# Attention units of a two-layer hybrid backbone step: score, softmax and value steps put in another order on four engines, with the convolution taps dealt out anew

## The chip, the cores and the metric

The program runs on one core of a Trainium2 chip. The metric is the device time of one execution in microseconds (us). All arithmetic is in 32-bit floats.

## The reference

Two layers with shared structure work on 128 context tokens and 256 latent tokens, 384 rows in all, model width 1024. Each layer is

```python
h = rms_norm(x, n1) * (1.0 + sc1) + sh1
proj = h @ w_in
q, k, v, u = jnp.split(proj, [Q_W, Q_W + KV_W, Q_W + 2 * KV_W], axis=-1)
...
attn = block_attention(q, k_all, v_all)
conv = conv_module(u, dw_w, dw_b, ln_g, ln_b)
x = x + g1 * (jnp.concatenate([attn, conv], axis=-1) @ w_out)
h2 = rms_norm(x, n2) * (1.0 + sc2) + sh2
x = x + g2 * grouped_moe(h2, w_router, b_router, wg, wu, wd)
```

The attention has 8 query heads on 2 key heads of 64 columns. Context rows see the 128 context keys; latent rows see 128 cached and 256 latent keys in one softmax. The convolution is a depthwise one of 31 taps over 512 channels, followed by a layer norm and a SiLU. The mixture has 16 experts with 512 hidden columns, two of which each token uses. `sh1` to `g2` are six rows of 1024 that a product of a conditioning vector with `w_mod` gives.

## The kernel before

**Weights.** All weights stream through `big`, a ring of 2 MB slots. Six are free at all times; two more (slots 6 and 7) hold the normalized rows, the transposed rows and shift and scale outside of the expert part, and join the ring for the experts. SyncE issues every load in a fixed order and waits before each for `slot_used` of the slot, which TensorE's last matmul on its old content signals. So loads run ahead of the work until the ring is full, and then follow it.

**Order of a layer.** TensorE transposes the rows, projects them, then computes attention and, in `vector` and `unit_fill`, the conditioning rows as filler; then the output projection (`project_out`, L1720 to L1737), the router and the experts (`expert`, L1847). VectorE computes the convolution taps (`taps`, L1129, one instruction of 128x384 for each channel block and tap), rope, the row maxima, the reciprocal sums and the layer norm. ScalarE computes exponentials and takes results out of PSUM. GpSimd scales the probabilities. Each engine has its own list of instructions, written by hand, and the engines meet at semaphores.

**The attention units.** The unit of attention is `u = 3 * j + t`, head pair `j` (0 to 3) and tile of 128 rows `t` (0 to 2), 12 units in a layer. A unit of `t = 0` (context rows) has one chunk of 128 keys, the others have three, so that their tiles are 128x768 for both key heads against 128x256. One unit is this chain:

- `scores(u)` (TensorE, L1650) writes two PSUM banks, 3 and 4 for even units, 5 and 6 for odd ones;
- `score_max(u)` (VectorE, L1220) gives the negated row maxima;
- `softmax(u)` (ScalarE, L870) writes the exponentials into `prob` and the row sums, then signals `exp_done`;
- `inverse_sum(u)` (VectorE, L1227) gives the reciprocals;
- `share(u)` (GpSimd, L621) multiplies them into `prob` and signals `prob_ready`;
- `prob_transposed(u)` (TensorE, L1659) transposes 128x128 blocks into PSUM banks 1 and 2;
- `take_probT(u)` (ScalarE, L880) copies them to `probT`;
- `weighted_values(u)` (TensorE, L1665) multiplies with the values into bank 7. After each third unit `take_attention` (ScalarE, L885) takes bank 7.

On VectorE, `UNIT_TAPS[u]` taps go into unit `u`, 26 in all (80 more come before rope and 18 within it). Taps alternate between two channel blocks up to the tenth of these 26; the last 16 are all on one block, each on the result of the one before. On TensorE, `UNIT_FILL[u]` pieces of `unit_fill` (L1521) go into unit `u`, 16 in all: two groups of eight matmuls with 2 columns stationary and 512 moving. VectorE takes the first group with `mod_take(l, 8)` (L1027 and L1032), which the second group waits for, and the second with `mod_take(l, 9)`. `conv_back` (L1679) transposes the finished convolution into banks 3, 4 and 5.

Before the change, TensorE's loop runs `i` from 0 to 13 and puts three units into one turn: it waits for `exp_done` of unit `i` and computes `scores(i + 2)`, then `weighted_values(i - 2)`, then `prob_transposed(i - 1)`, then the filler. VectorE's turn `u` is the maximum of unit `u + 1`, the reciprocal of unit `u`, then the taps. `prob` has three buffers and `probT` one.

Of the kernel before, what the change touches and what calls it, by code (L numbers as in the profile page):

```python
# [5 lines left out]
ALU = mybir.AluOpType  # L6
# [6 lines left out]
P = 128  # L13
# [122 lines left out]
EARLY_TAPS, ROPE_TAPS, BETWEEN_TAPS, LATE_TAPS = 80, 6, 0, 0  # L136
UNIT_TAPS = [2, 2, 3, 3, 2, 3, 3, 2, 3, 3, 0, 0]
assert sorted(CONV_ORDER) == [(m, n) for m in range(CM) for n in range(TAPS)]
# [71 lines left out]

UNIT_FILL = [1, 1, 2, 2, 1, 1, 2, 1, 2, 2, 1, 0, 0, 0]
assert sum(UNIT_FILL[:6]) == KD and sum(UNIT_FILL) == 2 * KD
assert EARLY_TAPS + TILES * ROPE_TAPS + sum(UNIT_TAPS) == CM * TAPS
# [26 lines left out]
def build(nc, x_prompt, x_sample, cache_k, cache_v, c, c_ctx, w_mod, b_mod, norm1_g, norm2_g, w_in, q_norm_g,  # L240
# [6 lines left out]
    with ExitStack() as ctx:  # L247
# [66 lines left out]

        prob = scr[:, 0:6 * 384].rearrange("p (b g n) -> p b g n", b=3, g=KV_HEADS)
        probT = scr[:, 6 * 384:8 * 384].rearrange("p (g n) -> p g n", g=KV_HEADS)
        part = qk[:, 0:2, 0:SEG]
# [239 lines left out]
        def _(pool):  # L557
# [25 lines left out]
            for l in range(LAYERS):  # L583
# [37 lines left out]
                def share(u):  # L621

                    n = P * len(KEY_CHUNKS[u % TILES])
                    p_ = prob[:, u % 3, :, 0:n]
                    pool.wait_ge(rinv_ready, l * UNITS + u + 1)
                    g.tensor_tensor(p_, p_, stats(RI + 2 * (u % 3), 2).unsqueeze(2).broadcast_to([P, 2, n]), ALU.mult)\  # L626
                        .then_inc(prob_ready, 1)
# [115 lines left out]
        def _(act):  # L743
# [40 lines left out]
            for l in range(LAYERS):  # L784
# [85 lines left out]
                def softmax(u):  # L870

                    n = P * len(KEY_CHUNKS[u % TILES])
                    act.wait_ge(nmax, l * UNITS + u + 1)
                    for g_ in range(KV_HEADS):
                        at = 2 * (u % 2) + g_
                        ins = a.activation(prob[:, u % 3, g_, 0:n], ps[:, SCORE_BANK[u % 2] + g_, 0:n], ACT.Exp,
                                           bias=stats(NM + at), accum_out=stats(RS + at))
                    ins.then_inc(exp_done, 1)

                def take_probT(u):  # L880
                    n = P * len(KEY_CHUNKS[u % TILES])
                    act.wait_ge(t_ps, l * UNITS + u + 1)
                    a.copy(probT[:, :, 0:n], ps[:, 1:3, 0:n]).then_inc(probT_ready, 1)

# [5 lines left out]
                softmax(0)  # L890
                for i in range(UNITS + 2):
                    if i + 1 < UNITS:
                        softmax(i + 1)
                    if i >= 4 and i % TILES == 1:
                        take_attention(i // TILES - 1)
                    if 1 <= i <= UNITS:
                        take_probT(i - 1)
                for t in range(TILES):
# [94 lines left out]
        def _(dve):  # L993
# [79 lines left out]
            for l in range(LAYERS):  # L1073
# [153 lines left out]
                def inverse_sum(u):  # L1227

                    dve.wait_ge(exp_done, l * UNITS + u + 1)
                    v.reciprocal(stats(RI + 2 * (u % 3), 2), stats(RS + 2 * (u % 2), 2)).then_inc(rinv_ready, 1)  # L1230

# [21 lines left out]
                for u in range(UNITS):  # L1253
                    if 0 < u < UNITS - 1:
                        score_max(u + 1)
                    inverse_sum(u)
                    if u == 6:
                        mod_take(l, 8)
                    taps(UNIT_TAPS[u])
                mod_take(l, 9)  # L1260
                for t in range(TILES):
# [228 lines left out]
        def _(pe):  # L1490
# [78 lines left out]
            for l in range(LAYERS):  # L1569
# [89 lines left out]
                def prob_transposed(u):  # L1659
                    for g_ in range(KV_HEADS):  # L1660
                        for n in range(len(KEY_CHUNKS[u % TILES])):
                            mm = pe.transpose(ps[:, 1 + g_, n * P:(n + 1) * P], prob[:, u % 3, g_, n * P:(n + 1) * P], ident)  # L1662
                    mm.then_inc(t_ps, 1)

                def weighted_values(u):  # L1665
# [5 lines left out]
                    for n, c_ in enumerate(ks):  # L1671
                        for g_ in range(KV_HEADS):
                            mm = pe.matmul(ps[g_ * HD:(g_ + 1) * HD, 7, (TILES - 1 - t) * P:(TILES - t) * P],  # L1673
                                           vall[:, c_, g_ * HD:(g_ + 1) * HD], probT[:, g_, n * P:(n + 1) * P],
                                           start=(n == 0), stop=(n == len(ks) - 1))
# [313 lines left out]
```

## Time and profile before

| | us |
|---|---|
| runs of the kernel | 1082.48, 1089.15, 1089.2; median 1089.15 |
| the profiled execution | 1082.48, span 1080.7 |
| TensorE busy | 931.5 |
| VectorE busy | 416.1 |
| TensorE clock granted, mean | 0.941 of 2.4 GHz |
| attention units of layer 0 | 135.18 to 179.50 |
| attention units of layer 1 | 654.53 to 699.85 |

The span is the profiler's time from the first to the last instruction; the execution's own time is 1.8 us longer. Durations below are of that one execution. In the timelines a row that merges several instructions has their number at its end (x3), the time at which the first starts and how long it is until the last ends; a 32-bit matmul leaves two records, a transpose one. Because work is pipelined, the next instruction can start before the duration in the row has passed.

### The profile page before, as it was taken

The page shows a single profiled execution, that of the slowest core. Times are in us where ns is not written, and L with a number is a line of the kernel's source. Part 1 is how long each engine was busy: PE and PEld are TensorE (multiplying, and loading weights), DVE is VectorE, ACT ScalarE, POOL GpSimd, SP SyncE. Part 2 cuts the span into 40 slices and gives each one's busy share as a digit, 9 for nine tenths or more (in the row PEclk, how much of TensorE's full clock was granted, in tenths as well). Part 3 has the DMA queues.
Part 4 walks back from the last instruction along what each step waited for, and adds up shares of the span by engine and source line. Part 5 has one row for each costly group of instructions (what it writes and reads, how often), then busy time and mean ns, then how long its engine had stood idle before and what let it go on. Part 6 is the DMA issues. An engine that isn't in the chain of part 4 may idle for free. (4 is left out here: it accounts for less than half of the span.)

```text
span 1080.7 us, 12311 instructions
## 1 busy us (share of the span) xinstructions
PE 931.5 (86%) x4788; PEld 439.6 (41%) x4788; DVE 416.1 (39%) x876; ACT 152.8 (14%) x342; POOL 141.8 (13%) x200
## 2 busy tenths in 40 slices
PE   3799999986998989987699988999589988989786
PEld 2655534453333333333256543445433333333232
DVE  0179896156111110111445998814620111110107
ACT  1100254120000000000121014502000000000011
POOL 1100345111100000000221024511110000000010
PEclk9899999988999999998899998999599998999999
DMA  9937996289999997999960368526876999999942
GB/s 337 383 129 291 274 270 267 88 296 377 422 420 423 426 409 280 426 425 420 366 240 25 146 204 279 196 78 228 345 278 238 421 420 429 424 419 427 419 139 78
DMA packets 64699, 328.59 MB, mean 304 GB/s; under 512 B 7577, under 2 KB 10313, under 8 KB 48213
## 3 DMA queue, kind: packets, MB, share of 16 engines
q1 hardware_dynamic: 44352, 277.89, 65.4%
q0 software_dynamic: 9072, 27.89, 7.0%
q10 hardware_dynamic: 11172, 21.42, 6.0%
q8 instruction: 67, 1.10, 0.4%
q14 instruction: 36, 0.29, 0.1%
HBM read 305.88 MB, written 21.30 MB: 303 GB/s over the span
## 5 line engine op out<-in xcount | busy, mean ns | idle before, releaser
L1815 PE MATMUL ps<-big 128*64 128x512 f32 x1024 | 239.8, 620 | 33.9 <-DMA big<-in_w_up_dram 16.6
L1831 PE MATMUL ps<-big,scr 128*64 128x512 f32 x624 | 148.9, 617 | 5.6 <-DVE scr L1451 4.3
L1146 DVE SCALAR_TENSOR_TENSOR scr<-scr,convw 128x384 f32<-128x384 f32 x240 | 151.3, 683 | 2.1
L1500 PE MATMUL ps<-big 128*128 128x384 f32 (+2 forms) x448 | 147.5, 492 | 5.1 <-ACT big L806 5.1
L1815 PEld LDWEIGHTS ps<-big 128*64 128x64 f32 x1024 | 79.2, 142 | 170.1 <-issue 158.6
L1464 DVE TENSOR_TENSOR scr<-ps,scr 128x256 f32<-128x256 f32 x32 | 13.6, 424 | 272.0 <-ACT scr L975 272.0
L1500 PEld LDWEIGHTS ps<-big 128*128 128x128 f32 x448 | 85.9, 193 | 64.4 <-issue 24.3
L1734 PE MATMUL ps<-big 128*128 128x512 f32 x192 | 84.7, 596 | 3.9 <-ACT big L845 2.7
L1831 PEld LDWEIGHTS ps<-big,scr 128*64 128x64 f32 x624 | 49.6, 142 | 91.5 <-issue 90.5
L1516 PE MATMUL ps<-big,cs_rep 128*32 128x256 f32 x640 | 47.4, 451 | 14.2 <-DMA big<-in_w_mod_dram 14.2
L1815 PE MATMUL ps<-big,scr 128*64 128x512 f32 x224 | 53.0, 629 | 5.9 <-DVE scr L1440 5.9
L975 ACT ACTIVATE scr<-ps 128x256 f32<-128x256 f32 x32 | 12.3, 383 | 317.4 <-PE ps L1815 317.3
L1734 PEld LDWEIGHTS ps<-big 128*128 128x128 f32 x192 | 35.7, 190 | 46.4 <-issue 41.1
L668 POOL DMA_INDIRECT scr<-h_rows,slot_tok x16 | 15.4, 962 | 287.2 <-PE ps L1799 251.2
L1431 DVE COPY big<-ps 128x512 f32<-128x512 f32 x32 | 20.6, 685 | 50.7 <-PE ps L1799 50.7
L626 POOL TENSOR_TENSOR scr<-scr,stat 128x768 f32<-128x768 f32 (+1 forms) x24 | 33.0, 1378 | 41.7 <-DVE stat L1230 41.7
L1516 PEld LDWEIGHTS ps<-big,cs_rep 128*32 128x32 f32 x640 | 21.8, 127 | 33.4 <-issue 22.4
L925 ACT COPY scr<-ps 128x512 f32<-128x512 f32 x32 | 18.7, 586 | 114.5 <-PE ps L1831 114.5
L1799 PE MATMUL ps<-table_sb,scr 128*128 128x128 f32 x128 | 20.1, 305 | 16.8 <-DMA scr<-h_rows,slot_tok 16.8
L1824 PE MATMUL ps<-table_sb,scr 128*128 128x128 f32 x78 | 18.3, 317 | 17.2 <-DVE scr L1447 9.8
L1534 PE MATMUL ps<-big,cs_rep 128*2 128x512 f32 x64 | 32.0, 608 | 0.0
L1815 PEld LDWEIGHTS ps<-big,scr 128*64 128x64 f32 x224 | 16.3, 143 | 37.4 <-issue 30.6
(231 smaller groups left out, 800.9 us busy)
## 6 DMA issues: line engine op xcount, KB each, us to landing
big<-in_w_gate_dram SPq DMA_DIRECT2D x32, 2048.0 KB, 19.2
big<-in_w_up_dram SPq DMA_DIRECT2D x32, 2048.0 KB, 24.2
big<-in_w_down_dram SPq DMA_DIRECT2D x32, 2048.0 KB, 21.4
big<-in_w_mod_dram SPq DMA_DIRECT2D x23, 2048.0 KB, 15.5
big<-in_w_in_dram SPq DMA_DIRECT2D x6, 2048.0 KB, 23.8
expert_rows<-scr ACTq DMA_DIRECT2D x68, 128.0 KB, 8.5
expert_rows<-x ACTq DMA_DIRECT2D x1, 7168.0 KB, 42.5
big<-in_w_out_dram SPq DMA_DIRECT2D x8, 512.0 KB, 18.4
```

Source lines behind the costliest of these rows:

```text
L626: g.tensor_tensor(p_, p_, stats(RI + 2 * (u % 3), 2).unsqueeze(2).broadcast_to([P, 2, n]), ALU.mult)\
L925: a.copy(ybuf[:, j, :], ps[:, YB + j, :]).then_inc(y_taken, 1)
L1146: v.scalar_tensor_tensor(out, span, w, out, ALU.mult, ALU.add).then_inc(conv_step[m], 1)
L1431: ins = v.tensor_copy(hT[i % 2][:, 4 * b:4 * b + 4, :].rearrange("p k n -> p (k n)"), ps[:, XT + b, :])
L1500: mm = pe.matmul(out, stationary(k), moving(k), start=(k == 0), stop=(k == n - 1))
L1516: mm = pe.matmul(ps[lane * LP:(lane + 1) * LP, mod_bank(l, j), 0:LW], cs_rep[:, k, :], w[:, lane * LW:(lane + 1) * LW], start=(k == 0), st ...
L1534: mm = pe.matmul(ps[0:2, mod_bank(l, c), :], cs_rep[:, k, 0:2], slot_k(slot_of(n), b - a)[:, k - a, (c - 8) * SEG:(c - 7) * SEG], start=(k ...
L1734: mm = pe.matmul(ps[:, out_bank(t, n), :], hT[t][:, k, :], slot_w(s)[:, k, :], start=(k == 0), stop=(k == KD - 1))
L1799: mm = pe.transpose(ps[:, XT + m // 4, m % 4 * P:(m % 4 + 1) * P], xs[:, i % 2, m::KD], ident)
L1815: mm = pe.matmul(ps[b * TT:(b + 1) * TT, bank, :].rearrange("p (m n) -> p m n", m=2), tokens(k), w[:, :, k, b * HF:(b + 1) * HF], start=(k ...
L1824: mm = pe.transpose(ps[:, bank, m * P:(m + 1) * P], rows[:, m:HF:2], ident)
L1831: mm = pe.matmul(ps[b * TT:(b + 1) * TT, bank, :], src[:, k % 2 * P + k // 2 * TT:k % 2 * P + (k // 2 + 1) * TT], w[:, k, b * SEG:(b + 1) ...
```

## The change

It concerns only the attention units. TensorE's turn `u` now begins with a wait for `prob_ready` of unit `u` and `prob_transposed(u)`; `scores(u + 2)` and `weighted_values(u - 1)` come behind it. VectorE's turn has the maximum of unit `u + 1`, then the taps, then the reciprocal of unit `u`. The taps of the units and the filler are dealt out anew. `prob` and `probT` have two buffers each. ScalarE's turn is the exponentials of unit `u + 1`, then the copy of unit `u`.

```diff
-UNIT_TAPS = [2, 2, 3, 3, 2, 3, 3, 2, 3, 3, 0, 0]
+UNIT_TAPS = [1, 4, 4, 1, 4, 4, 1, 4, 3, 0, 0, 0]
...
-UNIT_FILL = [1, 1, 2, 2, 1, 1, 2, 1, 2, 2, 1, 0, 0, 0]
+UNIT_FILL = [1, 2, 2, 1, 2, 2, 1, 2, 2, 1, 0, 0]
...
-        prob = scr[:, 0:6 * 384].rearrange("p (b g n) -> p b g n", b=3, g=KV_HEADS)
-        probT = scr[:, 6 * 384:8 * 384].rearrange("p (g n) -> p g n", g=KV_HEADS)
+        prob, probT = (scr[:, n * 4 * 384:(n + 1) * 4 * 384].rearrange("p (b g n) -> p b g n", b=2, g=KV_HEADS)
+                       for n in range(2))
...
                 softmax(0)
-                for i in range(UNITS + 2):
-                    if i + 1 < UNITS:
-                        softmax(i + 1)
-                    if i >= 4 and i % TILES == 1:
-                        take_attention(i // TILES - 1)
-                    if 1 <= i <= UNITS:
-                        take_probT(i - 1)
+                for u in range(UNITS):
+                    if u + 1 < UNITS:
+                        softmax(u + 1)
+                    take_probT(u)
+                    if u and u % TILES == 0:
+                        take_attention(u // TILES - 1)
+                take_attention(PAIRS - 1)
...
                 for u in range(UNITS):
-                    if 0 < u < UNITS - 1:
-                        score_max(u + 1)
+                    if u == 5:
+                        mod_take(l, 8)
+                    if u:
+                        if u + 1 < UNITS:
+                            score_max(u + 1)
+                    taps(UNIT_TAPS[u])
                     inverse_sum(u)
-                    if u == 6:
-                        mod_take(l, 8)
-                    taps(UNIT_TAPS[u])
-                mod_take(l, 9)
+                    if u == 10:
+                        mod_take(l, 9)
...
-                for i in range(UNITS + 2):
-                    if i + 2 < UNITS:
-                        pe.wait_ge(exp_done, l * UNITS + i + 1)
-                        scores(i + 2)
-                    if i >= 2:
-                        weighted_values(i - 2)
-                    if 1 <= i <= UNITS:
-                        pe.wait_ge(prob_ready, l * UNITS + i)
-                        if i == 1:
-                            pe.wait_ge(mod_taken, taken_at(l, 3))
-                        prob_transposed(i - 1)
-                    unit_fill(l, i)
-                    if i == UNITS - 1:
+                for u in range(UNITS):
+                    pe.wait_ge(prob_ready, l * UNITS + u + 1)
+                    if u == 0:
+                        pe.wait_ge(mod_taken, taken_at(l, 3))
+                    else:
+                        pe.wait_ge(probT_ready, l * UNITS + u)
+                    prob_transposed(u)
+                    if u + 2 < UNITS:
+                        scores(u + 2)
+                    if u:
+                        weighted_values(u - 1)
+                    unit_fill(l, u)
+                    if u == UNITS - 2:
                         conv_back(0)
                         conv_back(1)
-                    if i == UNITS:
-                        conv_back(2)
+                conv_back(2)
+                weighted_values(UNITS - 1)
```

The first place is TensorE at the start of the units of layer 0, the instructions as the program has them. Before: L1655 is `scores`, L1534 the filler, L1662 `prob_transposed`, L1673 `weighted_values`; the first row is the scores of unit 0, the second those of units 1 and 2.

```order
L1655 MATMUL ps<-scr 128x128 x2
L1655 MATMUL ps<-scr 128x384 x4
L1534 MATMUL ps<-big,cs_rep 2x512
L1655 MATMUL ps<-scr 128x128 x2
L1662 MATMUL ps<-table_sb,scr 128x128 x2
L1534 MATMUL ps<-big,cs_rep 2x512
L1655 MATMUL ps<-scr 128x384 x2
L1673 MATMUL ps<-scr 64x128 x2
L1662 MATMUL ps<-table_sb,scr 128x128 x6
L1534 MATMUL ps<-big,cs_rep 2x512 x2
```

With the change the same lines are three higher (L1658, L1537, L1665, L1676).

```order
L1658 MATMUL ps<-scr 128x128 x2
L1658 MATMUL ps<-scr 128x384 x2
L1665 MATMUL ps<-table_sb,scr 128x128 x2
L1658 MATMUL ps<-scr 128x384 x2
L1537 MATMUL ps<-big,cs_rep 2x512
L1665 MATMUL ps<-table_sb,scr 128x128 x6
L1658 MATMUL ps<-scr 128x128 x2
L1676 MATMUL ps<-scr 64x128 x2
L1537 MATMUL ps<-big,cs_rep 2x512 x2
L1665 MATMUL ps<-table_sb,scr 128x128 x6
L1658 MATMUL ps<-scr 128x384 x2
L1676 MATMUL ps<-scr 64x128 x6
```

The scores of unit 2 stood ahead of the transposes of unit 0 and now stand behind them; so it is in every unit.

The second place is VectorE from the first maximum of layer 0 on. Before: L1224 is `score_max`, L1230 `inverse_sum`, L1146 the taps.

```order
L1224 TENSOR_REDUCE stat<-ps 128x2 x2
L1230 RECIPROCAL stat<-stat 128x2
L1146 SCALAR_TENSOR_TENSOR scr<-scr,convw 128x384 x2
L1224 TENSOR_REDUCE stat<-ps 128x2
L1230 RECIPROCAL stat<-stat 128x2
L1146 SCALAR_TENSOR_TENSOR scr<-scr,convw 128x384 x2
L1224 TENSOR_REDUCE stat<-ps 128x2
```

With the change L1231 is `inverse_sum`.

```order
L1224 TENSOR_REDUCE stat<-ps 128x2 x2
L1146 SCALAR_TENSOR_TENSOR scr<-scr,convw 128x384
L1231 RECIPROCAL stat<-stat 128x2
L1224 TENSOR_REDUCE stat<-ps 128x2
L1146 SCALAR_TENSOR_TENSOR scr<-scr,convw 128x384 x4
L1231 RECIPROCAL stat<-stat 128x2
L1224 TENSOR_REDUCE stat<-ps 128x2
```

The taps have moved from behind the reciprocal to ahead of it, and between the maximum of the next unit and the reciprocal of this one.

## Rows read from the trace of the kernel before

**Rows 1.** The page: TensorE's busy time.
```profile
PE 931.5 (86%) x4788; PEld 439.6 (41%) x4788; DVE 416.1 (39%) x876; ACT 152.8 (14%) x342; POOL 141.8 (13%) x200
```

**Rows 2.** Busy time of the engines by stretches; granted clock, DMA share, GB/s.
```profile
core 0: us, PE busy (x) PEld busy (x) DVE busy (x) ACT busy (x) POOL busy (x), PEclk, DMA share, GB/s
135.00:140.00 5.00, 3.40 (x18) 1.32 (x14) 3.14 (x6) 3.21 (x9) 0.89 (x1) 0.82 1.05 278
...
165.00:170.00 5.00, 5.00 (x31) 2.02 (x30) 4.86 (x8) 2.70 (x9) 2.34 (x2) 1.00 1.03 406
...
180.00:185.00 5.00, 5.00 (x13) 2.29 (x12) 3.33 (x5) 2.06 (x3) 3.16 (x4) 1.00 0.16 57
...
655.00:660.00 5.00, 3.13 (x14) 0.85 (x12) 3.53 (x7) 3.21 (x9) 0.90 (x1) 0.84 1.07 238
...
705.00:710.00 5.00, 5.00 (x13) 2.21 (x12) 0.00 (x0) 0.00 (x0) 0.27 (x1) 1.00 0.00 0
```

**Rows 3.** Timeline of layer 0, start of the units: first scores, reciprocal and share.
```profile
start us, us, engine line op out<-in xcount [idle before <-releaser]
135.18 1.90 PE L1655 MATMUL ps<-scr 64*128 64x128 f32 x8
...
138.66 0.17 DVE L1230 RECIPROCAL stat<-stat 128x2 f32<-128x2 f32 x1 [0.57 <-ACT scr L876]
...
138.92 0.89 POOL L626 TENSOR_TENSOR scr<-scr,stat 128x256 f32<-128x256 f32 x1 [4.61 <-DVE stat L1230]
```

**Rows 4.** Timeline of layer 0, end of the units: values, attention copy, output projection.
```profile
178.09 0.88 PE L1673 MATMUL ps<-scr 128*64 128x128 f32 x12 [0.45 <-ACT scr L883]
...
179.02 0.48 ACT L888 COPY big<-ps 128x384 f32<-128x384 f32 x1 [0.98 <-PE ps L1673]
...
179.55 10.57 PE L1734 MATMUL ps<-big 128*128 128x512 f32 x24 [0.58 <-ACT big L888]
```

**Rows 5.** Timeline of layer 0, units in the steady state.
```profile
146.25 0.92 PE L1655 MATMUL ps<-scr 64*128 64x384 f32 x4
...
147.09 0.88 PE L1673 MATMUL ps<-scr 128*64 128x128 f32 x12
...
147.38 0.94 DVE L1224 TENSOR_REDUCE stat<-ps 128x2 f32<-128x768 f32 x1
...
147.90 0.87 PE L1662 MATMUL ps<-table_sb,scr 128*128 128x128 f32 x6
148.25 0.15 DVE L1230 RECIPROCAL stat<-stat 128x2 f32<-128x2 f32 x1
...
148.70 1.88 PE L1534 MATMUL ps<-big,cs_rep 128*2 128x512 f32 x4
...
150.51 0.49 PE L1655 MATMUL ps<-scr 64*128 64x128 f32 x4
...
151.74 0.44 PE L1662 MATMUL ps<-table_sb,scr 128*128 128x128 f32 x2
...
164.11 0.41 DVE L1224 TENSOR_REDUCE stat<-ps 128x2 f32<-128x256 f32 x1
```

**Rows 6.** Timeline of GpSimd: a small share and a large one, both without taps beside them.
```profile
157.87 0.60 POOL L626 TENSOR_TENSOR scr<-scr,stat 128x256 f32<-128x256 f32 x1 [1.36 <-DVE stat L1230]
...
171.52 1.47 POOL L626 TENSOR_TENSOR scr<-scr,stat 128x768 f32<-128x768 f32 x1 [2.09 <-DVE stat L1230]
```

**Rows 7.** Timeline of VectorE: taps of one block, of two in turn, beside a share.
```profile
62.28 10.43 DVE L1146 SCALAR_TENSOR_TENSOR scr<-scr,convw 128x384 f32<-128x384 f32 x16
...
109.15 3.26 DVE L1146 SCALAR_TENSOR_TENSOR scr<-scr,convw 128x384 f32<-128x384 f32 x6
...
151.19 2.33 DVE L1146 SCALAR_TENSOR_TENSOR scr<-scr,convw 128x384 f32<-128x384 f32 x2
```

**Rows 8.** Timeline of VectorE: the first of the two instructions of `mod_take(0, 8)`.
```profile
157.70 0.66 DVE L1027 TENSOR_TENSOR big<-ps,big 2x512 f32<-2x512 f32 x1
```

**Rows 9.** Timeline of TensorE in layer 1: filler, small scores and transposes, one after the other.
```profile
658.88 1.77 PE L1534 MATMUL ps<-big,cs_rep 128*2 128x512 f32 x2
660.59 0.80 PE L1655 MATMUL ps<-scr 64*128 64x128 f32 x4
661.32 0.69 PE L1662 MATMUL ps<-table_sb,scr 128*128 128x128 f32 x2
```

More of the change, by code:

```diff
@@ L208, in taken_at @@
     return l * len(TAKES) + TAKES.index(j) + 1
-UNIT_FILL = [1, 1, 2, 2, 1, 1, 2, 1, 2, 2, 1, 0, 0, 0]
-assert sum(UNIT_FILL[:6]) == KD and sum(UNIT_FILL) == 2 * KD
+UNIT_FILL = [1, 2, 2, 1, 2, 2, 1, 2, 2, 1, 0, 0]
+assert sum(UNIT_FILL[:5]) == KD and sum(UNIT_FILL) == 2 * KD
 assert EARLY_TAPS + TILES * ROPE_TAPS + sum(UNIT_TAPS) == CM * TAPS
@@ L623, in share @@
                     n = P * len(KEY_CHUNKS[u % TILES])
-                    p_ = prob[:, u % 3, :, 0:n]
+                    p_ = prob[:, u % 2, :, 0:n]
                     pool.wait_ge(rinv_ready, l * UNITS + u + 1)
-                    g.tensor_tensor(p_, p_, stats(RI + 2 * (u % 3), 2).unsqueeze(2).broadcast_to([P, 2, n]), ALU.mult)\
+                    g.tensor_tensor(p_, p_, stats(RI + 2 * (u % 2), 2).unsqueeze(2).broadcast_to([P, 2, n]), ALU.mult)\
                         .then_inc(prob_ready, 1)
@@ L875, in softmax @@
                         at = 2 * (u % 2) + g_
-                        ins = a.activation(prob[:, u % 3, g_, 0:n], ps[:, SCORE_BANK[u % 2] + g_, 0:n], ACT.Exp,
+                        ins = a.activation(prob[:, u % 2, g_, 0:n], ps[:, SCORE_BANK[u % 2] + g_, 0:n], ACT.Exp,
                                            bias=stats(NM + at), accum_out=stats(RS + at))
@@ L882, in take_probT @@
                     act.wait_ge(t_ps, l * UNITS + u + 1)
-                    a.copy(probT[:, :, 0:n], ps[:, 1:3, 0:n]).then_inc(probT_ready, 1)
+                    a.copy(probT[:, u % 2, :, 0:n], ps[:, 1:3, 0:n]).then_inc(probT_ready, 1)
                 def take_attention(j):
@@ L1227, in inverse_sum @@
                 def inverse_sum(u):
+                    at = 2 * (u % 2)
                     dve.wait_ge(exp_done, l * UNITS + u + 1)
-                    v.reciprocal(stats(RI + 2 * (u % 3), 2), stats(RS + 2 * (u % 2), 2)).then_inc(rinv_ready, 1)
+                    v.reciprocal(stats(RI + at, 2), stats(RS + at, 2)).then_inc(rinv_ready, 1)
                 def ln_stats(t):
@@ L1661, in prob_transposed @@
                         for n in range(len(KEY_CHUNKS[u % TILES])):
-                            mm = pe.transpose(ps[:, 1 + g_, n * P:(n + 1) * P], prob[:, u % 3, g_, n * P:(n + 1) * P], ident)
+                            mm = pe.transpose(ps[:, 1 + g_, n * P:(n + 1) * P], prob[:, u % 2, g_, n * P:(n + 1) * P], ident)
                     mm.then_inc(t_ps, 1)
@@ L1673, in weighted_values @@
                             mm = pe.matmul(ps[g_ * HD:(g_ + 1) * HD, 7, (TILES - 1 - t) * P:(TILES - t) * P],
-                                           vall[:, c_, g_ * HD:(g_ + 1) * HD], probT[:, g_, n * P:(n + 1) * P],
+                                           vall[:, c_, g_ * HD:(g_ + 1) * HD], probT[:, u % 2, g_, n * P:(n + 1) * P],
                                            start=(n == 0), stop=(n == len(ks) - 1))
```

## The prediction

> **What bounds the kernel now.** I read the page first, for which engine is busy: TensorE, 931.5 of 1080.7 us [rows 1]. Since that is an average over stages, I then took the table by stretches, and in it the stage that the change touches. In the middle of the attention units TensorE is busy 5.00 of 5.00 us and VectorE 4.86 [rows 2]. So no chain of waits sets the pace there; three units in one turn keep both engines fed, and it is their own work that takes the time. The units of layer 0 take from the first scores at 135.18 to the last attention copy at 179.02 + 0.48 = 179.50, that is 44.3 us [rows 3, 4]. In layer 1 they take 45.3 us by the same two instructions (654.53 to 699.85, in the table above).
>
> Next: is the end of that stage on the path? The output projection starts 0.05 us after that copy and waited for it [rows 4]. Then the loads: at 165 to 170 us the DMA engines are busy at 406 GB/s, but at 180 to 185 us they are down to 57, and at 705 to 710 us, at the same point of layer 1, to 0 [rows 2]. The ring is full and its next slots come free only when TensorE has done its work behind the units. A later end of the units thus moves projection, slot releases and the experts' loads alike; nothing is there to take it up. What a unit stage grows by, I count in full.
>
> **What the change makes of a unit.** Now `scores(u + 2)` stand behind `prob_transposed(u)`, which waits for `share(u)`, which waits for `inverse_sum(u)`, which stands behind the taps of unit u. And the next thing on VectorE is the maximum of unit u + 2, which waits for those scores; behind it are queued the taps of unit u + 1 and its reciprocal. So there is a ring over three engines, with one turn per unit, in which every step waits for the one before:
>
> reciprocal, share, transposes, scores, maximum, taps, reciprocal of the next unit.
>
> Its steps, each from its start to the start of the next:
> - reciprocal to share: 138.92 - 138.66 = 0.26 [rows 3].
> - share: 0.60 small, 1.47 large [rows 6]. Before, a large one ran beside taps, and two taps then took 2.33 us [rows 7]. In the ring no taps run beside a share, so I take the undisturbed times of both.
> - end of the share to the transposes: in the trace TensorE always comes later than the share, so no row has this. Nearest are 0.03 us from ScalarE to VectorE (no more than a handover) and, from the scores, 147.38 - (146.25 + 0.92) = 0.21 [rows 5]. I take 0.1; the ends move the sum by 1 us a layer.
> - transposes: six to the next work 0.80 (148.70 - 147.90); two 0.36, the row's 0.44 less the same overlap [rows 5].
> - scores to maximum: 1.13 large (147.38 - 146.25); small 0.49 + 0.21 = 0.70 [rows 5].
> - maximum to the next on VectorE: 0.87 large (148.25 - 147.38), 0.33 small (0.41 less the same overlap) [rows 5].
> - taps: 10.43 / 16 = 0.65 each in one block, where each waits for the one before, 3.26 / 6 = 0.54 with two blocks in turn [rows 7].
>
> The turn from unit u to u + 1, without taps, holds the large or small form of each:
> - t = 0 (small share and transposes, large scores): 0.26 + 0.60 + 0.1 + 0.36 + 1.13 + 0.87 = 3.32
> - t = 1 (large, but scores of a t = 0 unit): 0.26 + 1.47 + 0.1 + 0.80 + 0.70 + 0.33 = 3.66
> - t = 2 (all large): 0.26 + 1.47 + 0.1 + 0.80 + 1.13 + 0.87 = 4.63
>
> Units 0 to 9 have such a turn: 4 x 3.32 + 3 x 3.66 + 3 x 4.63 = 38.2. Between them lie the taps of units 1 to 9, 25 in number: 9 x 0.54 + 16 x 0.65 = 15.3. The single tap of unit 0 lies ahead of the first reciprocal, which still waits for ScalarE (0.57 idle [rows 3]): about nothing.
>
> `mod_take(l, 8)` now stands ahead of the maximum of unit 6 and so inside the ring: two instructions of 0.66 [rows 8], 1.3. It also waits for the last filler of its group, which TensorE issues behind the scores of unit 6 and the values of unit 3: from the scores on 0.42 + 0.36 + 2 x 0.86 (TensorE's steps [rows 5]: the filler is half of 148.70 to 150.51) + 0.2 = 2.7, against 0.70 that the maximum itself waits, so 2.0 more. Together 3.4 (1.3 if that wait were hidden).
>
> Start: 138.66 - 135.18 = 3.5, as before [rows 3]. End, from the reciprocal of unit 10: its share is over after 0.26 + 1.47 = 1.73; meanwhile `mod_take(l, 9)` delays the reciprocal of unit 11 by 1.3, so that share 11 follows at once, to 3.2. Six transposes of unit 10, two matmuls' worth of values (0.36) and the eight of `conv_back` (about 1.0) are done at 1.83 + 0.80 + 0.36 + 1.0 = 4.0; then 0.80 + 0.1 for the transposes of unit 11, 0.80 for its copy, 0.9 for the values and 0.5 for the attention copy with its handover [rows 4]: 7.1.
>
> Sum of a layer at full clock: 3.5 + 38.2 + 15.3 + 3.4 + 7.1 = 67.5 us, against 44.3. So +23.2 a layer, +46.4 in all (the 1.0 us by which layer 1 is slower already stays in its start).
>
> The rest costs nothing: the second buffer of `probT` ends a wait that a later share would now outlast; of `prob` two are enough, since the exponentials of unit u + 2 come behind the transposes of u anyway. GpSimd's four stores behind share 1 lie in a turn of over 5 us. SyncE's loads that wait for the filler's slots come later by up to 20 us, into stretches in which the DMA engines idle [rows 2].
>
> **TensorE's clock.** In three turns TensorE's own steps are 0.36 + 2 x 0.80 transposes, 2 x 0.84 + 0.42 scores (147.09 - 146.25 and the small one), 2 x 0.81 + 0.36 values, 5 x 0.86 filler: 10.3 us, in a ring of 3.32 + 3.66 + 4.63 + 9 x 0.6 = 17.0. It will be 60% busy, with a gap in every turn. Two stretches of before have that share: 135 to 140 us with 3.40 of 5 busy at a granted clock of 0.82, and 655 to 660 with 3.13 at 0.84 [rows 2]. In the second the filler at 658.88 us ran with the clock at its lower level, 1.2 GHz. What that costs: the filler 660.59 - 658.88 = 1.71 instead of 0.86 to 0.9; small scores 0.73 instead of 0.42; two transposes 0.61 instead of 0.36 (0.69 less its overlap) [rows 9]. Six transposes then grow by about 0.48. Large scores have no row at that level: they lie between the 0.31 of the small ones and three times it; I take 0.64. In the ring lie transposes and scores: 0.89, 0.79 and 1.12 a turn, in ten turns 9.3. The 16 fillers grow by 13 in all, mostly beside taps. Were the clock low throughout, a layer would cost up to 9.3 + 13 = 22 more; at full clock throughout, 0. By the two stretches it is low for a part; I take 6 a layer, +12, a little over a quarter of that bound.
>
> The Trainium skill (TensorE: Matmul & The Clock Gate, "Why this matters for your kernels") warns of idle gaps between bursts of matmuls, after which the clock goes back to its half level; by that rule, the new ring, with a gap in each turn, costs more than its waits. The trace agrees: clock 0.84 where TensorE was busy for 3.13 of 5 us [rows 2].
>
> The profiled execution took 1082.48 us: 1082.5 + 46.4 + 12 = 1140.9. It is the fastest of the three runs; their median is 6.7 higher. Without knowing which the changed kernel will resemble, I add half: 1144 us.
>
> **Rivals.**
> - *The clock stays full.* For it: at 165 to 170 us, and at 180 to 185, it is 1.00; against it the two stretches above. 1082.5 + 46.4 + 3.3 = 1132 us.
> - *The clock is low nearly throughout*, since once low, TensorE's work is stretched, but gaps remain: 1082.5 + 46.4 + 2 x 20 + 3.3 = 1172 us.
> - *Separating taps and shares wins* (the other side). VectorE at 4.86 of 5 us is as much the bound as TensorE, and two taps beside a large share cost 2.33 instead of 1.1 to 1.3 us. Eight large shares a layer, two layers, 1.0 each: -16, so 1082.5 - 16 + 3.3 = 1070 us. This decides only if the ring's waits stay hidden under the engines' work, that is if a turn of t = 1 or 2 takes no more than the some 3.6 us of now; the handovers alone with their share, transposes and scores are 3.7 and 4.6 without a tap. The Trainium skill (SBUF — State Buffer, "Who interferes with whom") has it that GpSimd and VectorE take turns on a shared port for a whole instruction; the trace agrees in kind (2.33 against 1.3 us), and that rule speaks for this rival.
> - *The loads take it up.* If the experts were waiting for their weights anyway, later units would cost nothing: 1083 to 1089 us. For it: the DMA engines are busy to about 180 us. Against it: 57 and 0 GB/s right behind the units [rows 2].
>
> **How the numbers follow.** Forecast 0.62 (own range 1134 to 1160); full clock 0.20; low throughout 0.10; loads take it up 0.03; separation wins 0.02; something else, slower, 0.03. A run of this kernel can be told from another by about 1%. Slower by over 1%: 0.62 + 0.20 + 0.10 + 0.03 = 0.95; within 1% 0.03; faster 0.02. The range 1126 to 1168 holds the first two cases and the nearer part of the third.
>
> **What would show it.** VectorE idle before L1224, put down to the scores (L1658), 2.3 to 3.8 us in each of units 2 to 11; GpSimd idle before its share for the taps' time; TensorE's wait before L1665 put down to L626 (the share). Units of about 67 to 74 us from the first scores to the attention copy, in both layers, TensorE around 60% busy in them, clock below 1.00 in several stretches of 5 us. Taps at 0.54 and 0.65 with large shares at 1.47 throughout. From the copy to the end, the same time as before within a few us. Wrong would be: units near 44 us (no ring), or units near 68 us and a total near 1089 (taken up by loads), or 88 us (the clock).

## The result and the profile after

The changed kernel takes 1146.62 us (median of four runs, 1140.95 to 1148.07) against 1087.04 us of the kernel before in the runs beside it (four, 1082.48 to 1089.2). The ratio is 1.0544, 95% interval 1.0491 to 1.0599: slower. The forecast was 1144 us.

The profiled execution took 1149.91 us, with a span of 1148.1. The page of it, busy time by engine, answers to [rows 1]; then the waits in the units of layer 0, longest first in total (engine, line, who was waited for: total us, times, longest):

```profile
PE 956.9 (83%) x4788; PEld 444.9 (39%) x4788; DVE 400.4 (35%) x876; ACT 153.9 (13%) x342; POOL 137.6 (12%) x200
```

```profile
POOL scr L626 <- DVE stat L1231: 51.9, 12, 10.6
PEld ps L1665 <- POOL scr L626: 32.9, 12, 7.5
ACT scr L883 <- PE ps L1665: 30.0, 12, 4.9
DVE stat L1224 <- PE ps L1658: 29.4, 10, 4.8
```

The same instructions are executed in the same numbers, and VectorE is even busy for 16 us less. What is new are the waits, and they close a ring: the share waits for the reciprocal (L1231), the transposes (L1665) for the share, the maximum (L1224) for the scores (L1658), which stand behind the transposes. Each comes about once a unit. Before, in the units of layer 0, the maximum waited for its scores for 0.9 us in all:

```profile
DVE stat L1224 <- PE ps L1655: 0.9, 2, 0.7
```

One turn of the ring, from the reciprocal of unit 3 to that of unit 4, in the timeline of layer 0:

```profile
157.90 0.16 DVE L1231 RECIPROCAL stat<-stat 128x2 f32<-128x2 f32 x1
158.14 0.62 POOL L626 TENSOR_TENSOR scr<-scr,stat 128x256 f32<-128x256 f32 x1 [3.46 <-DVE stat L1231]
159.00 0.44 PE L1665 MATMUL ps<-table_sb,scr 128*128 128x128 f32 x2
159.36 0.92 PE L1658 MATMUL ps<-scr 64*128 64x384 f32 x4
160.33 0.96 DVE L1224 TENSOR_REDUCE stat<-ps 128x2 f32<-128x768 f32 x1 [2.27 <-PE ps L1658]
161.20 2.57 DVE L1146 SCALAR_TENSOR_TENSOR scr<-scr,convw 128x384 f32<-128x384 f32 x4
163.69 0.16 DVE L1231 RECIPROCAL stat<-stat 128x2 f32<-128x2 f32 x1
```

Nothing on this path overlaps anything else on it: 5.79 us, where the sum had 3.32 + 4 x 0.65 = 5.92. And this is how the units begin and end in both layers, as in [rows 3, 4]:

```profile
137.04 1.14 PE L1658 MATMUL ps<-scr 64*128 64x128 f32 x8
...
208.84 0.48 ACT L888 COPY big<-ps 128x384 f32<-128x384 f32 x1 [1.41 <-PE ps L1676]
...
687.59 2.08 PE L1658 MATMUL ps<-scr 64*128 64x128 f32 x8
...
758.21 0.48 ACT L888 COPY big<-ps 128x384 f32<-128x384 f32 x1 [1.41 <-PE ps L1676]
```

Layer 0: 209.32 - 137.04 = 72.3 us (44.3 before). Layer 1: 758.69 - 687.59 = 71.1 us (45.3 before). Together 53.8 us more. The spans of the two profiled executions differ by 67.4. The other 13.6 lie outside the units: 1.9 ahead of them, 3.2 between the layers' units, 8.6 behind those of layer 1. The code there is the same. Over the profiled executions of all kernels of this case the stretch behind the units of layer 1 took between 380.8 and 391.2 us, in no order that follows their edits. It goes roughly with the clock that TensorE was granted there: 0.93 where it took 380.8 to 383.2 us (before, e1, e5 and e6), 0.91 where it took 389.2 to 391.2 (after, e3, e7, e9 and e11), but also 0.91 in e10 with 383.6. Besides, the profiled execution of before is the shortest of its four, and that of after is longer than any of its others. The medians, 59.6 apart, are nearer to the units.

The clock. By stretches, columns as in [rows 2]:

```profile
137.00:209.00 72.00, 51.58 (x260) 21.68 (x260) 30.82 (x62) 23.47 (x65) 20.08 (x24) 0.79 0.66 200
...
165.00:170.00 5.00, 4.55 (x17) 2.22 (x18) 0.00 (x0) 0.80 (x1) 0.39 (x1) 0.50 0.68 273
...
185.00:190.00 5.00, 1.61 (x14) 0.51 (x10) 3.32 (x6) 1.62 (x5) 1.47 (x1) 1.00 0.00 0
```

TensorE is busy for 72% of the units, part of it stretched. Its granted clock is 0.79 in the units of layer 0 and 0.82 in those of layer 1, where it was 0.98 and 0.95 before. The DMA engines are idle at 185 to 190, and over the units of layer 0 they moved hardly more than before (201 GB/s for 72.3 us against 315 for 44.3, that is 14.5 against 14.0 MB), so little was loaded ahead in the added time. What the lower clock does to the ring shows best around `mod_take(0, 8)`:

```profile
165.45 1.54 PE L1665 MATMUL ps<-table_sb,scr 128*128 128x128 f32 x6 [3.41 <-POOL scr L626]
...
168.27 3.28 PE L1537 MATMUL ps<-big,cs_rep 128*2 128x512 f32 x4
...
171.59 0.68 DVE L1027 TENSOR_TENSOR big<-ps,big 2x512 f32<-2x512 f32 x1 [7.74 <-PE ps L1537]
172.38 0.68 DVE L1032 SCALAR_TENSOR_TENSOR big<-big 2x512 f32<-2x512 f32 x1
172.99 0.40 DVE L1224 TENSOR_REDUCE stat<-ps 128x2 f32<-128x256 f32 x1
```

At the lower clock, 0.50 at 165 to 170 us, six transposes take 1.54 instead of 0.87 us and four filler records 3.28 instead of 1.88. VectorE waits 7.74 us, with the maximum of unit 6, four taps and the reciprocal of unit 5 queued behind. From the reciprocal of unit 4 (163.69) to that of unit 5 (175.79) it is 12.1 us.

### The profile page after: what moved, and what is told of

It is laid out like the page before. It is cut to its first block and busy times, and to the rows that moved or that the text cites. A ratio compares the mean times of both kernels' runs of the same rounds, so it can differ in the third digit from the quotient of the medians.

```text
span 1148.1 us, 12333 instructions
## 1 busy us (share of the span) xinstructions
PE 956.9 (83%) x4788; PEld 444.9 (39%) x4788; DVE 400.4 (35%) x876; ACT 153.9 (13%) x342; POOL 137.6 (12%) x200
## 5 line engine op out<-in xcount | busy, mean ns | idle before, releaser
L1818 PE MATMUL ps<-big 128*64 128x512 f32 x1024 | 242.2, 625 | 34.1 <-issue 12.1
L1834 PE MATMUL ps<-big,scr 128*64 128x512 f32 x624 | 156.5, 644 | 6.9 <-DVE scr L1454 3.6
L1146 DVE SCALAR_TENSOR_TENSOR scr<-scr,convw 128x384 f32<-128x384 f32 x240 | 134.4, 612 | 2.2
L1467 DVE TENSOR_TENSOR scr<-ps,scr 128x256 f32<-128x256 f32 x32 | 13.6, 424 | 280.4 <-ACT scr L975 280.3
L1834 PEld LDWEIGHTS ps<-big,scr 128*64 128x64 f32 x624 | 50.4, 147 | 99.8 <-issue 96.7
L975 ACT ACTIVATE scr<-ps 128x256 f32<-128x256 f32 x32 | 12.3, 384 | 318.8 <-PE ps L1818 318.8
L1665 PE MATMUL ps<-table_sb,scr 128*128 128x128 f32 x112 | 21.7, 334 | 39.9 <-POOL scr L626 39.8
L1818 PE MATMUL ps<-big,scr 128*64 128x512 f32 x224 | 49.6, 595 | 5.9 <-DVE scr L1443 5.9
L1737 PEld LDWEIGHTS ps<-big 128*128 128x128 f32 x192 | 35.7, 190 | 46.4 <-issue 41.1
L626 POOL TENSOR_TENSOR scr<-scr,stat 128x768 f32<-128x768 f32 (+1 forms) x24 | 28.4, 1182 | 103.3 <-DVE stat L1231 103.3
L1537 PE MATMUL ps<-big,cs_rep 128*2 128x512 f32 x64 | 40.6, 758 | 0.0
L1665 PEld LDWEIGHTS ps<-table_sb,scr 128*128 128x128 f32 x112 | 14.9, 167 | 65.0 <-POOL scr L626 64.2
L1224 DVE TENSOR_REDUCE stat<-ps 128x2 f32<-128x768 f32 (+1 forms) x24 | 18.7, 779 | 60.7 <-PE ps L1658 60.7
L1802 PE MATMUL ps<-table_sb,scr 128*128 128x128 f32 x128 | 20.1, 305 | 17.3 <-DMA scr<-h_rows,slot_tok 17.3
```

The source lines that it names most:

```text
L626: g.tensor_tensor(p_, p_, stats(RI + 2 * (u % 2), 2).unsqueeze(2).broadcast_to([P, 2, n]), ALU.mult)\
L1146: v.scalar_tensor_tensor(out, span, w, out, ALU.mult, ALU.add).then_inc(conv_step[m], 1)
L1224: v.tensor_reduce(stats(NM + 2 * (u % 2), 2), ps[:, at:at + 2, 0:n], AX.X, ALU.max, negate=True)\
L1537: mm = pe.matmul(ps[0:2, mod_bank(l, c), :], cs_rep[:, k, 0:2], slot_k(slot_of(n), b - a)[:, k - a, (c - 8) * SEG:(c - 7) * SEG], start=(k ...
L1737: mm = pe.matmul(ps[:, out_bank(t, n), :], hT[t][:, k, :], slot_w(s)[:, k, :], start=(k == 0), stop=(k == KD - 1))
L1802: mm = pe.transpose(ps[:, XT + m // 4, m % 4 * P:(m % 4 + 1) * P], xs[:, i % 2, m::KD], ident)
```

## The experiments

Each kernel ran beside the kernel before. "Units" is the time from the first scores to the last attention copy in its one profiled execution, for layer 0 and layer 1, read as above. An edit that shortens the waits also raises the granted clock in the units (0.79 and 0.82 in after; 0.88 and 0.85 in e1, 0.93 and 0.90 in e2, 0.94 and 0.92 in e3), so its gain holds a part of the clock's cost.

| kernel | median us | before beside it | ratio, 95% interval | units, us |
|---|---|---|---|---|
| before | | | | 44.3, 45.3 |
| after | 1146.62 | 1087.04 | 1.0544, 1.0491 to 1.0599 | 72.3, 71.1 |
| e1 | 1130.86 | 1088.72 | 1.0408, 1.0366 to 1.0450 | 64.0, 63.9 |
| e2 | 1119.94 | 1088.72 | 1.0297, 1.0258 to 1.0337 | 57.2, 58.7 |
| e3 | 1106.67 | 1088.72 | 1.0169, 1.0130 to 1.0208 | 51.5, 51.8 |
| e4 | 1134.67 | 1088.72 | 1.0442, 1.0392 to 1.0492 | 68.5, 69.5 |
| e5 | 1130.44 | 1089.34 | 1.0399, 1.0366 to 1.0433 | 63.4, 64.4 |
| e6 | 1089.74 | 1089.34 | 0.9999, 0.9977 to 1.0020 | 45.3, 43.8 |
| e7 | 1152.28 | 1089.34 | 1.0565, 1.0534 to 1.0595 | 57.3, 57.4 |
| e8 | 1088.91 | 1089.34 | 0.9995, 0.9977 to 1.0012 | 44.3, 44.3 |
| e9 | 1107.27 | 1087.95 | 1.0156, 1.0111 to 1.0201 | 50.2, 51.7 |
| e10 | 1127.07 | 1087.95 | 1.0359, 1.0321 to 1.0396 | 64.2, 63.5 |
| e11 | 1096.26 | 1088.32 | 1.0060, 1.0033 to 1.0087 | 46.2, 46.3 |

**e1: scores first.** Is the order on TensorE the cause, or are the smaller buffers?

```diff
+                    if u + 2 < UNITS:
+                        pe.wait_ge(exp_done, l * UNITS + u + 1)
+                        scores(u + 2)
                     pe.wait_ge(prob_ready, l * UNITS + u + 1)
...
                     prob_transposed(u)
-                    if u + 2 < UNITS:
-                        scores(u + 2)
```

> The changed kernel, with scores(u + 2) put back ahead of prob_transposed(u), behind a wait for exp_done of unit u as before; all else stays, the two buffers of prob and probT included. Theory (the ring of waits: share, transposes, scores, maximum, taps, reciprocal): the ring is opened at one place, the maximum no longer waits for the share of the same turn, but the transposes still do; units of a layer take some 66 us (61 to 71) instead of 72, total about 1135 us, faster than the changed kernel by 0.5 to 1.5%. Rival (two buffers instead of three are what holds it up, or the new tables of taps and filler): nothing here touches them, so 72 us a layer and about 1147 us.

Units of 64 us against 72 and 71: the order counts, so the buffers and the tables are not all of it. The gain per layer is 8.3 and 7.2 us. Two thirds of the loss remain, and the waits of layer 0 show why:

```profile
DVE stat L1224 <- PE ps L1658: 20.1, 8, 5.4
PEld ps L1665 <- POOL scr L626: 17.7, 8, 5.8
```

TensorE still waits for the share within each turn, and the scores of the next turn stand behind that wait. So the maximum still waits for them, 20.1 us in all after 29.4: the ring is now closed over two turns, and the taps are still in it.

**e2: reciprocal first.** The same question for VectorE.

```diff
-                    taps(UNIT_TAPS[u])
                     inverse_sum(u)
+                    taps(UNIT_TAPS[u])
```

> The changed kernel, with the reciprocal of unit u put back ahead of the taps of unit u; TensorE's order, buffers and tables stay as changed. Theory of the ring: the taps (25 of 0.54 to 0.65 us, 15.3 us a layer) leave the ring and run beside share, transposes and scores, slowed by the shares beside them; units of a layer some 57 us (53 to 60), total 1111 to 1122 us. Rival (buffers or tables): 72 us and 1147 us. A second rival (the order on TensorE alone is the cost, the taps' place is of no weight): also about 72 us.

57.2 and 58.7 us, 15.1 and 12.4 shorter: the taps have left the ring. Both rivals fall, since nothing but VectorE's order was touched. The reverse of this move, made alone on the kernel before, is e6.

**e3: both orders.** The two edits of e1 and e2 together.

> The changed kernel with both orders put back: scores ahead of the transposes, reciprocal ahead of the taps. It still has two buffers of prob and of probT, the new tables of taps and filler, the values one turn behind instead of two, and mod_take(l, 8) ahead of the maximum of unit 6. Theory of the ring: units of a layer 48 to 53 us, total 1097 to 1107 us, so that over four fifths of the loss are gone. Rival (buffers or tables): still about 72 us and 1147 us.

51.5 and 51.8 us, 1106.67 us. The units of both layers are 40.1 us shorter than in the changed kernel, three quarters of the 53.8 that they had grown by; the ratio falls from 1.0544 to 1.0169, by 69% of the loss. That is less than the four fifths expected, if not by much. The two orders add up rather than need each other: putting the scores first gains 8.3 and 7.2 us a layer while the reciprocal is late (e1) and 5.7 and 6.9 when it is early (e3 against e2); putting the reciprocal first gains 15.1 and 12.4 while the scores are late (e2) and 12.5 and 12.2 when they are early (e3 against e1). What is left, 6.8 us a layer, is the matter of e9 and e11.

**e4: TensorE kept busy.** Matmuls without a use in the idle time ahead of the large shares.

```diff
                     unit_fill(l, u)
+                    if (u + 1) % TILES and u < 9:
+                        for _ in range(10):
+                            pe.matmul(ps[64:P, 0, 0:P], ones[:, 0:64], tri, start=True, stop=True)
```

> The changed kernel, with ten matmuls of 64 stationary and 128 moving columns added on TensorE at the end of each turn u below 9 whose next unit is a large one (six turns a layer); they write partitions 64 to 127 of PSUM bank 0, which nothing reads, and fill most of the idle time before the next share. They take some 2 us at full clock. Theory (TensorE's clock at its lower level costs some 5 us a layer): the granted clock in the units stays nearer to 1.00, large transposes take 0.87 instead of 1.54 us in most turns, and units fall from 72 to 69 to 71 us in spite of 120 more matmuls. Rival (the clock costs nothing, since the ring waits elsewhere): the clock rises and the units stay at 72 us or longer.

By stretches of layers 0 and 1, the granted clock is now 0.94 and 0.95:

```profile
137.00:205.00 68.00, 58.29 (x380) 32.97 (x377) 30.72 (x62) 23.83 (x66) 20.33 (x25) 0.94 0.74 209
681.00:750.00 69.00, 57.94 (x380) 32.16 (x378) 30.89 (x62) 23.80 (x66) 20.33 (x25) 0.95 0.45 161
```

TensorE does 60 more matmuls a layer (120 records), and the units are shorter by 3.8 and 1.6 us. So some of the loss is the clock's, and this part is not the waits' own.

**e5: the taking of the filler out of the ring.**

```diff
-                    if u == 5:
-                        mod_take(l, 8)
...
                     inverse_sum(u)
+                    if u == 5:
+                        mod_take(l, 8)
```

> The changed kernel, with mod_take(l, 8) moved from ahead of the maximum of unit 6 to behind the reciprocal of unit 5, in the same turn. Theory (it holds the ring for its own 1.3 us and for its wait on the filler, 5 to 6 us at the lower clock in layer 0 of the trace of after): units of a layer shorter by 3.5 us at full clock and up to 7 where the clock is low, so 65 to 68 us, total about 1135 us. Rival (the maximum waits for its scores anyway, so this is hidden): 72 us and about 1147 us.

8.9 and 6.7 us a layer, more than the 3.4 of the sum. In layer 0 the filler that it waited for ran at the lower clock, and the turn falls from 12.11 to 5.93 us. In layer 1 that turn ran at full clock and falls from 9.48 to 6.17 only; the other 3.4 us are in the three turns behind it and in smaller differences. Those three take 6.33, 7.22 and 6.26 us in the changed kernel, where the clock was at its lower level in the first and the last of them for most of the time, and 4.93, 5.79 and 5.36 here, where it was so for half of the last. The rival is out.

**e6: the reciprocal behind the taps, on the kernel before.**

```diff
-                    inverse_sum(u)
                     if u == 6:
                         mod_take(l, 8)
                     taps(UNIT_TAPS[u])
+                    inverse_sum(u)
```

> The kernel before, with one part of the change alone: on VectorE the reciprocal of unit u stands behind mod_take and the taps of unit u; TensorE keeps the order of before, scores two units ahead and ahead of the transposes. Theory (the later reciprocal costs only where scores wait for the share, which they do not here): units of a layer 44 to 48 us, total within 1% of before, 1085 to 1093 us. Rival (the later share by itself delays the transposes and so everything): units 50 us or more, total over 1100 us.

No difference: ratio 0.9999. The later reciprocal, which costs 15.1 and 12.4 us a layer in the changed kernel (e2), costs nothing here. Scores ahead of the transposes of their turn don't explain that by themselves: in e1 they stand there too, and the late reciprocal still costs 12.5 and 12.2 us (e3 against e1), since the scores of the next turn stand behind transposes that wait for the share. What differs is that in the kernel before the transposes of a unit come one turn after its share, so that TensorE hardly ever waits for it, 0.2 us in layer 0 of e6 against 17.7 in e1:

```profile
PEld ps L1662 <- POOL scr L626: 0.2, 1, 0.2
```

The third buffer of `prob`, ScalarE's order and the tables differ as well, and no run moves the transposes alone, so this part is argued and not shown. A move is cheap or dear by what waits for it.

**e7: no taps in the units.** 106 early taps instead of 80, `UNIT_TAPS` all zero.

> The changed kernel, with the 26 taps of the units moved ahead of rope (106 early taps instead of 80, none in the units). Theory of the ring: its turns are then 3.3, 3.7 and 4.6 us, units of a layer 53 to 59 us, shorter by some 15; the taps come earlier, where VectorE is the later engine, and cost 26 x 0.54 to 0.65 = 14 to 17 us there, so that the total stays about the same, 1140 to 1155 us. Rival (taps in the ring run beside something): units shorter by much less than 15 us, total clearly over 1155 us.

57.3 and 57.4 us, 15.0 and 13.7 shorter than with the taps: by that much they had lengthened the ring, with what they cost in clock (0.88 in both layers here). The total stays, because they now lengthen the stretch ahead of rope: the first scores come at 150.6 instead of 137.0 us in layer 0, and in layer 1 it is 495.5 instead of 478.3 us from the end of the units to the next first scores.

**e8: filler in the idle time at the start, on the kernel before.**

```diff
+                unit_fill(l, 0)
+                unit_fill(l, 1)
                 for i in range(UNITS + 2):
...
-                    unit_fill(l, i)
+                    if i > 1:
+                        unit_fill(l, i)
```

> The kernel before, with the two filler pieces of turns 0 and 1 moved ahead of the first wait for exp_done, where TensorE idles 1.9 us for the table load and the first exponentials. Theory (TensorE's own work sets the pace of the units before): units of a layer shorter by 0.9 to 1.8 us, since 1.75 us of its work go into idle time and, in layer 1, the clock does not fall there; total 2 to 4 us less, 0.2 to 0.35%, hardly more than the measurement resolves. Rival (VectorE sets the pace): no change of the units.

A miss: 44.3 and 44.3 us, ratio 0.9995. In layer 1 the units are 1.0 us shorter, in layer 0 not at all. From one reciprocal to the next, units 0 to 10, the turns are those of before within 0.02 us in both layers; the 1.0 us of layer 1 lies behind the reciprocal of unit 10 (8.21 instead of 9.20). So 1.75 us less of work for TensorE in the loop don't shorten a turn, and TensorE's work is not what sets the pace up to there; VectorE, busy for 4.86 of 5 us in the middle of the units, is the nearest candidate, which no run tests by itself. This kernel is no faster than the one before.

**e9: the tables and `mod_take` nearly as before, too.** `mod_take(l, 8)` moves behind the reciprocal of unit 6.

```diff
-UNIT_TAPS = [1, 4, 4, 1, 4, 4, 1, 4, 3, 0, 0, 0]
+UNIT_TAPS = [2, 2, 3, 3, 2, 3, 3, 2, 3, 3, 0, 0]
...
-UNIT_FILL = [1, 2, 2, 1, 2, 2, 1, 2, 2, 1, 0, 0]
+UNIT_FILL = [1, 1, 2, 2, 1, 1, 2, 2, 2, 2, 0, 0]
```

> Both orders put back as in e3, and besides the taps of the units dealt as before (2, 2, 3, 3, 2, 3, 3, 2, 3, 3), the filler nearly so (first group in turns 0 to 5, as before), and mod_take(l, 8) behind the reciprocal of unit 6. Left of the change are the two buffers of prob and probT, transposes of unit u in turn u instead of u + 1, and values one turn behind. Theory (what e3 has left over before, 51.6 against 44.8 us a layer, is half from mod_take and the uneven taps, half from the transposes waiting for the share of their own turn): units of a layer 47 to 49 us, total 1093 to 1101 us. Rival (all of the rest is the shorter distance between the stages): as e3, 51 to 52 us and 1107 us. Other rival (the tables are all of it): as before, 44 to 45 us.

50.2 and 51.7 us against 51.5 and 51.8 of e3, and the same total: my theory was wrong here, and the rival of the shorter distance between the stages gave the time. With both orders put back, it hardly matters in sum how the taps are dealt and where `mod_take` stands; single turns do differ (in layer 0 the one from the reciprocal of unit 4 to that of unit 5 takes 2.87 us instead of 6.87, the one from unit 8 to 9 takes 5.80 instead of 3.85).

**e10: e4 and e5 together.**

> The changed kernel with two edits together: the ten added matmuls a turn of e4 (bank 0, partitions 64 to 127, read by nothing) and mod_take(l, 8) behind the reciprocal of unit 5 as in e5. In the trace of e4 the clock was still at its lower level around the wait of mod_take. Theory (the sum of the ring at full clock, 67.5 us less 3.4 for mod_take): clock close to 1.00 throughout, units of a layer 61 to 64.5 us, total 1122 to 1130 us. Rival (the ring is longer than the sum, the clock had no part): 64 us or more as in e5, in spite of the higher clock.

64.2 and 63.5 us, 0.8 longer and 0.9 shorter than e5 alone, whose units had the clock at 0.91 and 0.85, against 0.95 and 0.96 here. It does not tell the two apart: in e5 little of the clock's cost was left, and the added matmuls themselves hold a turn for 0.45 us where the taps are few (4.85 instead of 4.40 us from the reciprocal of unit 8 to that of unit 9). In layer 0 the clock still fell at the start of the units:

```profile
142.00:147.00 5.00, 5.00 (x15) 2.21 (x14) 3.15 (x6) 1.39 (x5) 0.40 (x1) 0.50 1.06 202
147.00:152.00 5.00, 5.00 (x33) 2.82 (x32) 2.32 (x5) 1.60 (x5) 3.07 (x5) 1.00 1.06 240
```

**e11: filler between scores and transposes, on e9.**

```diff
                         scores(u + 2)
+                    unit_fill(l, u)
                     pe.wait_ge(prob_ready, l * UNITS + u + 1)
...
                         weighted_values(u - 1)
-                    unit_fill(l, u)
```

> e9 with one more edit: TensorE's filler of turn u stands between scores(u + 2) and the wait for the share of unit u, instead of at the end of the turn. e9 is left at 50.2 and 51.7 us a layer where before has 44.3 and 45.3. Theory (what is left there is the share of a turn, 1.5 to 1.8 us with its handovers, of which scores cover only 0.84; before, the values and the transposes of the unit before covered it): the filler, 0.86 or 1.72 us, covers it, and units take 45 to 48 us, total 1088 to 1096 us. Rival (the time is lost at mod_take and at the clock, not at the share): 50 to 52 us and 1105 us as e9.

46.2 and 46.3 us, 4.0 and 5.4 less than e9. The waits in the units of layer 0, for e9 and then for e11:

```profile
PEld ps L1665 <- POOL scr L626: 7.0, 7, 2.1
PE ps L1665 <- POOL scr L626: 3.5, 4, 1.9
```

```profile
PEld ps L1665 <- POOL scr L626: 4.2, 4, 1.5
PE ps L1665 <- POOL scr L626: 1.3, 1, 1.3
```

So filler in front of the wait for the share gives back most of what e3 and e9 had left. Not all of it is the share's wait: the filler also ends earlier, and with that a wait of 1.18 us in `mod_take(0, 8)` is gone, which stands in a turn of VectorE that falls by 1.28 of the 4.0 us. The granted clock in the units is higher, too (0.95 and 0.95 against 0.93 and 0.88), so the rival has a part. With two buffers of `prob` the kernel is then nearly as good as before with three: ratio 1.0060. None of the kernels beats the kernel before.

## Why the prediction was right

**The stage and the path.** Before, the stage was full of work, and whatever it grew by would be paid. Held: over the kernels, the medians go with the units. e1, e2, e3 and e5 have units longer than before by 38.3, 26.2, 13.6 and 38.2 us in both layers, and medians by 42.1, 31.2, 18.0 and 41.1. The medians are 3 to 5 us more there, 5.8 in after (53.8 and 59.6), 7 in e9 (12.3 and 19.3), and in e4 2 less (48.4 and 46). That both engines' work set the pace before is not borne out for TensorE (e8). With one trace for each kernel and that scatter outside the units, I can't say whether these few us belong to the change.

**The ring.** It was forecast with its order of steps and its waits. e1 and e2 show that each of the two orders lengthens it, e3 that together they are three quarters of the loss; e6 shows that the late reciprocal is harmless in the kernel before. Most of the rest goes when filler covers the wait for the share (e11). The steps, measured against the sum:
- turns at full clock: 5.79 against 5.92 (unit 3), 5.79 against 5.82 to 6.26 (from unit 1 to 2 in e5, with four taps of both kinds), 4.93 against 5.17 to 5.28 (unit 2).
- the handovers are shorter than taken: scores to maximum 160.33 - 159.36 = 0.97 instead of 1.13, since the 0.21 of [rows 5] was measured where the maximum had other work ahead of it; share to transposes 165.45 - 165.40 = 0.05 instead of 0.1.
- shares at 1.47, undisturbed, as forecast.
- the end, from the reciprocal of unit 10 at 201.77, takes 7.55 instead of 7.1; the start 3.2 instead of 3.5 (3.5 in layer 1).
- the 1.0 us by which layer 1 was slower before does not lie in its start, as the prediction has it (3.5 us to the first reciprocal in both layers), but behind the reciprocal of unit 10 (9.2 against 8.2 us), and the changed kernel has it no more (7.5 in both).
- the turn behind unit 9 takes 3.83 instead of 3.32. There the filler and values of the turn before end later than the share: TensorE's own work, which the sum had left out.

**`mod_take`.** Taken at 3.4 a layer (its two parts, 1.3 and 2.0, make 3.3); undoing it gave 8.9 and 6.7 (e5). With the clock full in that turn (e4, and layer 1 of the changed kernel), the turn is 9.48 against 5.93 without it (e10): 3.5. The term was right at full clock, and too small by the clock's part in it, which the sum had only in its separate term.

**The clock.** 6 a layer was forecast. Turns of the changed kernel less the same turns at full clock in e4, e5 or e10, added up: 0.9 + 1.0 + 2.6 + 1.4 + 0.4 = 6.3 us in layer 0, 1.0 + 1.4 + 1.4 + 1.0 = 4.8 in layer 1. That TensorE would be around 60% busy was too low, 72% measured: the sum took its steps at full clock, and at the lower one they stretch (51.6 us busy in the units of layer 0, 41.3 before). The Trainium skill's rule (TensorE: Matmul & The Clock Gate, "Why this matters for your kernels") did speak against this change, and the trace agrees: 0.79 in the units of layer 0, with TensorE idle for 3.41 us ahead of the transposes at 165.45. That the clock is a cause is shown by e4 alone, for 3.8 and 1.6 us of it; e10 did not confirm it, and the rest rests on turns compared between traces.

**The sum.** 67.5 + 6 = 73.5 us a layer against 72.3 and 71.1: +58.4 forecast for the two, 53.8 found in the units. Of the 4.6 us too many, 1.0 is the one of layer 1, 0.9 the clock (12 against 11.1), and the rest, 1.3 to 1.4 a layer, the ring at full clock: the handover from scores to maximum, ten times 0.16 too long, is the largest part. That the total came out at 1146.62, within 3 of 1144, is in part luck: the time of before was taken at 1085.8 and is 1087.04 in the median, and 5.8 us of the medians' difference lie outside the units, for which the forecast had nothing.

**The signs.** VectorE's wait for the scores came ten times, 2.9 us each on average and 4.8 the longest, where 2.3 to 3.8 were forecast, and those for the reciprocal and the share as said. Missed were the share of TensorE's busy time and the time from the attention copy of layer 1 to the end, which was to stay within a few us and grew by 8.6.

**The rivals.** The clock was not full (0.79), nor low throughout. The loads took nothing up that shows: the median grew by more than the units did. Separating taps and shares did save work, 16 us of VectorE's busy time by the page (416.1 to 400.4), as much as that rival had counted; it was work in the shadow of the ring.

## What to carry to other kernels

When steps of several engines form a chain, look for the place at which the chain's next round stands in line behind its last step, on each engine's own list; the length of that ring, handovers included, is the least time of a round, however busy the engines were before. The same order can be harmless in one kernel and cost 12 to 15 us a layer in another (e6 against e2, and e1 against e3), by how many turns lie between a result and the step that waits for it. If a wait can't be moved, put the filler ahead of it and not behind it (e11), and take results of filler where nothing of the ring is queued behind (e5).

## What the runs showed of the hardware that was not expected

Useless matmuls can pay. In e4 they made the units 5.4 us shorter in the two layers, with the granted clock there at 0.94 and 0.95 instead of 0.79 and 0.82. The median of the whole program fell by 12 us (1146.62 to 1134.67, measured at different times, each beside the kernel before, at ratios 1.0544 and 1.0442, whose intervals just overlap); more than half of that lies outside the units, and no run shows that the added matmuls are its cause.

Outside the edited stage, the same code took from 380.8 to 391.2 us behind the units of layer 1 in profiled executions of these kernels, mostly longer where the granted clock there was lower (0.93 against 0.91). What moves the clock there no run shows.
